# A hybrid decoder layer: x tiles asked for behind later weight slabs, and two buffers for w_post

## The diff under test

The x tiles 4 to 7 are asked for when slab 2 of w_in (v) has landed, not slab 0 (q). The x tiles 8 and 9 are asked for when the slab C has landed, not slab 2. Ahead of them, at the same place, both halves of the mixer's gate ask for their bias and for w_post, the second half into a buffer of its own; each buffer has its own pair of semaphores. The two halves of the MLP's gate ask for theirs when the mixer's half of the same buffer has been used. The landing times that the scheduler takes for granted are new as well, so the order of the work can differ.

```diff
-LANDED = {"q": (50.5, 62.0, 73.0), "z": (84.0,), "sc": (92.0, 98.5, 108.5), "ada": (115.0, 122.0)}
-XLAND = [20.0, 21.0, 22.0, 23.0, 60.0, 62.0, 64.0, 66.0, 82.0, 84.0]
+LANDED = {"q": (50.5, 57.5, 64.5), "z": (81.0,), "sc": (88.5, 98.5, 106.0), "ada": (114.0, 122.0)}
+XLAND = [20.0, 21.0, 22.0, 23.0, 71.0, 74.0, 77.0, 80.0, 98.0, 101.0]
...
-        if j in (4, 5, 10):
-            P.add("sp", ("ada", j, 0, 0), 1.0, u, behind=[("dve", "ada", j, 0, 0)], listed=prior("sp", "ada", 5, 0, 0, 4) if j == 5 else [("sp", "ada", 5, 0, 0)] if j == 10 else [])
+        if j in (4, 5):
+            P.add("sp", ("ada", j, 0, 0), 1.0, u, behind=[("dve", "ada", j, 0, 0)], listed=prior("sp", "ada", j, 0, 0, 4))
...
-        bst = Arena(BS_BASE, 2048).alloc(2048, F32)
+        bsts = [Arena(BS_BASE + i * 2048, 2048).alloc(2048, F32) for i in range(2)]
...
-        bst_in = [sem("bst_in%d" % i) for i in range(2)]
+        bst_in = [sem("bst_in%d" % i) for i in range(4)]
...
-                    dve_at.wait_ge(bst_in[0], 16 * (u + 1))
-                    dve_at.wait_ge(bst_in[1], 16 * (u + 1))
+                    dve_at.wait_ge(bst_in[2 * (u % 2)], 16 * (u // 2 + 1))
+                    dve_at.wait_ge(bst_in[2 * (u % 2) + 1], 16 * (u // 2 + 1))
                     dve.tensor_tensor(out=Gs, in0=ps, in1=Gs, op=ALU.add).then_inc(ada_dve, 1)
                     dve_at.wait_ge(ada_dve, had + 1)
-                    dve.tensor_tensor(out=Gs, in0=Gs, in1=bst, op=ALU.mult).then_inc(ada_dve, 1)
+                    dve.tensor_tensor(out=Gs, in0=Gs, in1=bsts[u % 2], op=ALU.mult).then_inc(ada_dve, 1)
...
-            sp_at.wait_ge(win_in[0], 16)
+            def load_b(j):
+                vec, half, u = j // 2, j % 2, BST_USE[j]
+                cols = slice(half * 512, (half + 1) * 512)
+                sp.dma_start(out=(Gm if vec == 2 else Gf)[:, cols], in_=bada_d[j * 512:(j + 1) * 512].partition_broadcast(128)).then_inc(bst_in[2 * (u % 2)], 16)
+                sp.dma_start(out=bsts[u % 2], in_=(wpost_d if vec == 2 else wpostffn_d)[cols].partition_broadcast(128)).then_inc(bst_in[2 * (u % 2) + 1], 16)
+
+            sp_at.wait_ge(win_in[2], 16)
             for t in range(4, 8):
                 load_x(t, xe_in[t // 2])
-            sp_at.wait_ge(win_in[2], 16)
+            sp_at.wait_ge(win_in[WIN_C], 16)
+            load_b(4)
+            load_b(5)
             load_x(8, xin_in[0])
             load_x(9, xin_in[1])
 
-            def load_b(j):
...
-            load_b(4)
             for kind, idx, part, step in PLAN.listed["sp"]:
...
                     sp_at.wait_ge(ada_dve, ada_after[idx])
-                    load_b({4: 5, 5: 10, 10: 11}[idx])
+                    load_b({4: 10, 5: 11}[idx])
```

## The program it belongs to

```python
mod = (silu(c) @ w_ada + b_ada)[:, None, :]
sh_m, sc_m, g_m, sh_f, sc_f, g_f = split(mod, 6)

h = rmsnorm(x, pre_mix_norm_w) * (1 + sc_m) + sh_m
proj = h @ w_in                    # q, k, v | z | gates a, b | B, C, h of the short convolution
q, k, v = silu(causal_depthwise_conv(proj_qkv, dn_conv_w))   # width 4
o = gated_delta_rule_chunked(l2norm(q), l2norm(k), v, g, beta)
o_dn = rmsnorm(o, dn_norm_w) * silu(z)
y_sc = s_B * causal_depthwise_conv(s_C * s_h, sc_conv_w)     # width 3
y = concat(o_dn, y_sc) @ w_out
x = x + g_m * rmsnorm(y, post_mix_norm_w)                    # w_post

h = rmsnorm(x, pre_ffn_norm_w) * (1 + sc_f) + sh_f
x = x + g_f * rmsnorm(square(relu(h @ w_ff1)) @ w_ff2, post_ffn_norm_w)
```

## Baseline

| what | before |
|---|---|
| time, median of 3 | 949.2 us (948.87 to 949.21) |
| the profiled execution's own time | 949.75 us |
| its span on core 1, the slowest | 948.2 us |
| spans of all cores | 941.5 to 948.2 us |
| granted TensorE clock, mean of each core | 0.976 to 0.991 |
| TensorE busy | 848.3 us (89%) |
| VectorE busy | 563.8 us (59%) |
| ScalarE busy | 460.1 us (49%) |
| x load, 512 KB, issue to landing, median in 0 to 260 us | 8.9 us |
| b_ada load, 256 KB, the same | 8.4 us |
| w_post load, 256 KB, the same | 13.9 us |

### Profiler output for the unedited kernel

One profiled execution on the slowest core, in us unless ns is written; L12 is line 12 of the kernel. 1 busy time (PEld: TensorE's weight loads), 2 busy tenths in 40 slices (PEclk: granted clock), 3 DMA queues, 4 the chain that ended last, 5 costly groups with the idle time before them and its releaser, 6 DMA issues.

```text
span 948.2 us, 20484 instructions; the slowest of 8 cores (941.5 to 948.2 us)
## 1 busy us (share of the span) xinstructions
PE 848.3 (89%) x6864; PEld 534.5 (56%) x6864; DVE 563.8 (59%) x1058; ACT 460.1 (49%) x1088; POOL 203.0 (21%) x465
## 2 busy tenths in 40 slices
PE   0368867998999988999999999999999999999996
PEld 0234534565565644655456666666766766666763
DVE  1159958899999899888533353443535334354412
ACT  1459865877688877667532223222322322232311
POOL 6034432444233334233200010000100000010000
PEclk9998987999999999999999999999999999999999
DMA  8999956152016332039698021020212002021101
GB/s 173 154 204 186 167 85 118 42 98 46 4 29 105 81 56 34 13 53 159 104 176 142 16 89 24 30 72 13 89 24 80 22 27 86 12 89 23 46 1 45
DMA packets 57174, 71.50 MB, mean 75 GB/s; under 512 B 18800, under 2 KB 44528, under 8 KB 57072
## 3 DMA queue, kind: packets, MB, share of 16 engines
q0 software_dynamic: 32352, 38.82, 27.9%
q1 hardware_dynamic: 24720, 31.37, 10.9%
HBM read 96.93 MB, written 8.39 MB: 111 GB/s over the span
## 4 chain that ended last, share of the span: by engine, by line
PE 70%; DMA 9%; DVE 8%; issue 7%; ACT 4%; POOL 1%; DVEq 0%; ACTq 0%; POOLq 0%; SPq 0%
PE pb L1084 24%; PE pb L1113 18%; PE pb L912 15%; PE pb L924 5%; DMA arena<-w_in 5%; DMA arena<-arena 2%; DVE arena L1374 2%; DMA arena<-w_post 1%; DVE arena L1401 1%; PE pb L1025 1%; ACT arena L1133 1%; PE pb L1015 1%; PE pb L968 1%; DVE arena L1486 1%; PE pb L1006 1%
## 5 line engine op out<-in xcount | busy, mean ns | idle before, releaser
L912 PE MATMUL pb<-arena 128*128 128x512 bf16 x896 | 228.8, 390 | 11.2 <-DMA arena<-w_in 4.6
L1084 PE MATMUL pb<-arena 128*128 128x256 bf16 x2048 | 228.8, 273 | 5.8 <-DVE arena L1374 4.0
L1113 PE MATMUL pb<-arena 128*128 128x512 bf16 x1008 | 222.6, 379 | 0.0
L1084 PEld LDWEIGHTS pb<-arena 128*128 128x128 bf16 x2048 | 199.4, 98 | 38.1 <-issue 9.7
L1531 DVE TENSOR_TENSOR arena<-arena 128x512 bf16<-128x512 f32 x128 | 87.4, 691 | 153.5 <-ACT arena L1283 153.5
L1283 ACT ACTIVATE arena<-pb 128x512 f32<-128x512 f32 x128 | 76.3, 596 | 193.6 <-PE pb L1084 174.9
L1113 PEld LDWEIGHTS pb<-arena 128*128 128x128 bf16 x1008 | 98.6, 98 | 112.3
L912 PEld LDWEIGHTS pb<-arena 128*128 128x128 bf16 x896 | 80.2, 100 | 86.9 <-issue 23.7
L1401 DVE SCALAR_TENSOR_TENSOR arena<-arena 128x512 f32<-128x512 f32 x144 | 104.9, 751 | 15.7 <-ACT arena L1177 13.2
L1581 POOL TENSOR_SCALAR arena<-arena 128x1 f32<-128x1 f32 x64 | 14.0, 219 | 458.3 <-DVE arena L1539 229.2
L924 PE MATMUL pb<-arena 128*128 128x512 bf16 x256 | 59.1, 379 | 1.4 <-DVE arena L1427 1.4
(11 more groups left out here) (175 smaller groups left out, 1149.5 us busy)
## 6 DMA issues: line engine op xcount, KB each, us to landing
arena<-x SPq DMA_DIRECT2D x32, 512.0 KB, 4.9
arena<-w_ff POOLq DMA_DIRECT2D x16, 1024.0 KB, 17.2
arena<-w_ada POOLq DMA_DIRECT2D x12, 1024.0 KB, 18.0
out<-arena SPq DMA_DIRECT2D x15, 512.0 KB, 2.7
arena<-w_in POOLq DMA_DIRECT2D x7, 1024.0 KB, 76.5
arena<-w_out POOLq DMA_DIRECT2D x2, 1024.0 KB, 13.2
arena<-b_ada SPq DMA_DIRECT2D x4, 256.0 KB, 8.4
arena<-w_post SPq DMA_DIRECT2D x2, 256.0 KB, 13.9
```

Of the source, the lines that this page charges most:

```text
L912: i = pe.matmul(ps, lhsT=lhsT, rhs=rhs, start=(kc == 0), stop=(kc == 7))
L1084: i = pe.matmul(pbanks[n % 2][:, j * 256:(j + 1) * 256], lhsT=w[:, kc, c0:c0 + 128], rhs=yT[:, kc, g * 256:(g + 1) * 256], start=(kc == 0) ...
L1113: i = pe.matmul(pbanks[2 + 2 * t + nh], lhsT=hidT[b % 2][:, f, t * 128:(t + 1) * 128], rhs=ff2_s[:, fc, nh * 512:(nh + 1) * 512], start=(f ...
```

## Forecast, written ahead of the run

Between 50 and 150 us the wait for w_post's second half ends last, with all engines near full before and after. 949.2 - 12 (stall removed) + 1.5 (late tiles 1, rows half) = 938.7 us, range 932.5 to 945.

## On the chip

The kernel needs nearly the same time, 0.39% more.

The changed kernel takes 952.5 us (median of 7, 949.5 to 955.1), the kernel before 949.2 us beside it. The ratio is 1.0039, with a 95% interval of 1.0020 to 1.0058: a loss of some 3.7 us, where 938.7 us were forecast.

The account below looks back on a forecast made before the run.

Parts of the forecast that it names:

- The stall for w_post is worth 12 us and its removal reaches the end.: Gate, 130 to 150 us: two buffers end VectorE's wait and slow matmuls after it, 12 us, kept to the end.
- The slab of v lands near 65 us and the tiles come 13 us later.: Load queue: without 2 MB of x ahead, v lands near 65 instead of about 72; x 4 to 7 come 13 us later.
- This costs 1 us, since VectorE has the first group's work until 90 us.: Second pair's transposition moves from 86.95 to 90; VectorE, 9.54 of 10 us busy from 80 to 90, loses 1 us.
- The new order stood in the sum at nothing: Order of work on the engines: no term in the forecast sum; 3 us more only in the strongest contrary case.
- the way to the other side: Tiles land after 95, second group starts 12 us late, engines run dry, order costs 3 us: 952 us; slower had 0.06.
- The w_post rows among the slabs cost half a microsecond.: Load queue: bias and w_post rows, now among the slabs of w_in, may cost another half us.

## Review

### Why the prediction was wrong

The main cause of the loss is the late x tiles 4 to 7 together with the order of work that the scheduler lays out for them: the second group of tiles starts at 103.6 us instead of 88.5. With these tiles asked for early again, and the assumed landings of these tiles and the slabs put back, the ratio fell from 1.0039 to 0.9932: 10.2 us, as much as the buffer brings. Of the two, the order is the larger part. With two buffers and all requests where they were, the new order alone took the ratio from 0.9901 to 0.9972 (6.7 us); asking for tiles 4 to 7 later, on top of it, only to 0.9983 (1.0 us, intervals overlapping).

- **The stall for w_post is worth 12 us and its removal reaches the end.** Right in kind. With the two buffers alone the kernel took 939.75 us, a ratio of 0.9901 (some 9.4 us), and VectorE's idle time from 130 to 150 us fell from 10.1 to 0.3 us. The 12 us were taken from core 1, where VectorE stood for 11.2 us; on the other cores it stood for 8.3 to 11.4.
- **The slab of v lands near 65 us and the tiles come 13 us later.** Right: they were asked for at 63.9 instead of 51.6, 12.3 us later, and the first of them was there at 75.4.
- **This costs 1 us, since VectorE has the first group's work until 90 us.** This is the step that failed, with the next: the tiles and the order made for them were priced at 1 us and measured 7.8 (0.9983 against 0.9901 with the buffers alone, w_post and tiles 8 and 9 asked for early in both) to 10.2 us. The step measured the tiles' need by the transposition of the second pair, near 87 us. But the first of them is needed when ScalarE's list comes to it, at 69.8 us. ScalarE waited there for 4.1 to 5.6 us on every core, and since it also feeds VectorE and frees the projections' accumulators, both other engines ran short: VectorE idled 4.2 us from 70 to 80 instead of 0.7. TensorE stood for 6.24 us on the slowest core, its granted clock averaged 0.69 in that window, and the sixteen matmuls behind the wait took 5.55 us. VectorE also idled 7.7 us from 90 to 110 instead of 2.8, as the second group came late. The extra 8.5 us of the two windows take back most of the 9.6 that the buffer gave; that leaves the median core where it was, and the slowest core behind (below). That the later tiles add only 1.0 us once the new order is there does not bear the step out: with the tiles early this order waits 3.5 to 17.4 us per core for w_in slabs instead, so one wait is exchanged for another.
- **The new order stood in the sum at nothing**, and only the way to the other side gave it 3 us. With two buffers and all requests moved back but the new order kept, the kernel took 947.75 us, where the old order took 939.75 (ratios 0.9972 and 0.9901, 6.7 us). The second group is listed late, so it starts at 103.5 us even with its tiles there: the other work listed on TensorE between the second pair's transposition and the group's first matmuls takes 11.2 us in the changed kernel, and 3.6 before. Slab waits have a share in the 6.7 us, but on cores with slab waits of the same length (3.5 to 4.9 us, and 2.6 to 4.5) the MLP began some 5 us later than with the old order. When the scheduler was told of the landings as the trace has them, the wait in front of ScalarE all but went, but VectorE idled for 5.2 us from 80 to 90 and 6.6 from 90 to 110, and the ratio was 0.9998. Neither list that was tried repairs tiles that come late, and late tiles with the old list were not run.
- **The w_post rows among the slabs cost half a microsecond.** With tiles 8 and 9 and the w_post loads asked for right behind tile 7, and nothing else of the change undone, the ratio was 0.9983 against 1.0039, 5.3 us. The requests were not fully separated from each other, but with only one pair of bias and w_post loads ahead of tiles 8 and 9 no core waited for tile 8. On the changed kernel's slowest core tile 8 took 18.9 us to land, against 9.3 before, and ScalarE waited 4.72 us for it, on the chain that ended last. The time is that of the slowest core: in the profiled execution the median core starts the MLP at 484.7 us, 0.4 earlier than in the kernel before, and the slowest at 492.9, 3.2 later. Over all seven runs of the changed kernel the span was 944.9 us on the median core and 951.0 on the slowest, in the mean; in 21 runs of the kernel before it was 944.5 and 948.0.
- **The way to the other side** was that the second group starts 12 us late and the time is 952 us. It started 15 us late, and the time was 952.5. But this is no hit of its mechanism: its condition, tiles after 95 us, did not come about. They landed from 75 us on, and the group started 15 us late even where they landed early, as the order lists it there.

The account closes within the intervals: -9.9 in thousandths for the buffers alone, +8.2 for late tiles 4 to 7 with their order (0.9983 - 0.9901; 7.1 of it with the order alone), +5.6 for tiles 8 and 9 and the w_post loads, together +3.9. It is one path through the parts and not a sum of independent ones: with the change's order the single buffer alone gave 1.0018 (1.0005 to 1.0032), no worse than the changed kernel, because that order reaches the gate's second half 10.7 us after the first has begun instead of 5.4, which hides the reload.

### What to carry to other kernels

When a load is asked for later, look for the first instruction that reads it in the list of an engine that works in order, and at what stands behind it there; the later use and the busy share of another engine, by which the 1 us was set here, say nothing of it. Where a static schedule is built from assumed landings, changing them reorders the rest, so price the order and the transfer apart, and try each part of a combined change alone: here one part brought 9.4 us and the others took 13, half of it with the order. A single buffer costs only what its reload exceeds the distance between its two uses, which the same reordering can change.

### What was not expected of the hardware

- How long a 512 KB x tile took to land among the casting loads of the slabs went with what stood ahead of it in its own queue. For tiles 8 and 9 it was 8.7 to 10.4 us with nothing asked for just ahead of them (kernel before, mean of the two on each core), 12.4 to 13.8 us behind one bias and one w_post load of 256 KB each, and 14.8 to 19.6 us behind two of each (changed kernel, 18.9 for tile 8 on core 2). The last two asked at the same place, 83 to 89 us. The DMA share was about the same: 1.09 to 1.10 (70 to 90 us, before) and 0.94 to 1.13 (80 to 110 us, changed kernel).
- The wait for tile 8 fell on some cores only (4.72 us on core 2, 0.43 to 3.08 us on cores 3, 4 and 7, none on the others). So the spans ran from 940.6 to 951.2 us, where those of the kernel with the buffers alone lay between 933.5 and 936.6. But with no wait for tile 8 on any core (late tiles, one buffer) the slowest core's mean span was 950.0 us against 945.3 on the median core, so the wait is not the whole of the spread.
